# A sample unit's scores one part earlier, and parts ahead of the prompt's value products

**Profiler page.** One profiled execution on the slowest core, in us unless ns is written; L12 is line 12 of the kernel. 1 busy time (PEld: TensorE's weight loads), 2 busy tenths in 40 slices (PEclk: granted clock), 3 DMA queues, 4 the chain that ended last, 5 costly groups with the idle time before them and its releaser, 6 DMA issues.

```text
span 3351.5 us, 74457 instructions; the slowest of 8 cores (3317.0 to 3351.5 us)
## 1 busy us (share of the span) xinstructions
PE 2914.5 (87%) x24824; PEld 1648.3 (49%) x24824; DVE 1958.5 (58%) x3474; ACT 1344.1 (40%) x2026; POOL 516.3 (15%) x468
## 2 busy tenths in 40 slices
PE   1888888888678788888888888889999999999997
PEld 0555555555355555454555555444444444444444
DVE  0666676666676666557667666543555555455444
ACT  1454454444355444444555454332232332332321
POOL 3011111111212211111011010031120220210300
PEclk8999999999899899999999999989999999999999
DMA  9789997887986996587345353348344244253253
GB/s 168 136 160 168 163 172 160 159 155 133 212 146 110 166 122 112 87 155 137 73 83 107 65 112 74 73 145 215 120 146 151 104 167 146 75 189 125 86 192 117
DMA packets 166442, 451.10 MB, mean 135 GB/s; under 512 B 25795, under 2 KB 78275, under 8 KB 148779
## 3 DMA queue, kind: packets, MB, share of 16 engines
q0 software_dynamic: 75616, 196.37, 36.9%
q1 hardware_dynamic: 90463, 249.97, 24.5%
HBM read 578.28 MB, written 74.96 MB: 195 GB/s over the span
## 4 chain that ended last, share of the span: by engine, by line
PE 70%; issue 10%; DVE 10%; DMA 6%; ACT 3%; DVEq 1%; SPq 0%; ACTq 0%; POOL 0%; another core or an unknown queue 0%; POOLq 0%
PE ps_pair L489 38%; PE ps_pair L859 9%; PE ps_pair L709 5%; DMA sb_Xb<-pool,sb_ptT 3%; PE ps_pair L745 3%; PE ps_one L771 2%; PE ps_pair L623 2%; PE ps_pair L599 2%; DVE sb_smx L1548 2%; PE ps_one L639 1%; PE ps_one L760 1%; DVE sb_TG L1533 1%; DMA sb_ptT<-pt 1%; PE ps_pair L502 1%; PE ps_pair L750 1%
## 5 line engine op out<-in xcount | busy, mean ns | idle before, releaser
L489 PE MATMUL ps_pair<-sb_h2Tb,sb_w_fs 128*128 128x512 bf16 (+1 forms) x3040 | 630.9, 370 | 7.7 <-DVE sb_aT L1262 3.4
L1840 POOL DMA_INDIRECT sb_Xb<-pool,sb_ptT x256 | 243.0, 949 | 1662.2 <-PE ps_pair L599 485.8
L489 PEld LDWEIGHTS ps_pair<-sb_h2Tb,sb_w_fs 128*128 128x128 bf16 x3040 | 290.7, 99 | 342.8 <-issue 16.7
L1449 DVE TENSOR_REDUCE sb_mx<-ps_pair 128x1 f32<-128x512 f32 (+2 forms) x576 | 331.6, 617 | 71.0 <-PE ps_pair L599 46.1
L1125 ACT ACTIVATE sb_Ps<-ps_pair,sb_sm_n 128x1024 bf16<-128x1024 f32 (+1 forms) x136 | 145.4, 1069 | 516.3 <-DVE sb_sm_n L1550 291.6
L1136 ACT COPY sb_XT<-ps_pair 128x1024 bf16<-128x1024 bf16 x256 | 259.1, 1013 | 208.7 <-PE ps_pair L709 156.8
L709 PE MATMUL ps_pair<-sb_ident,sb_Xb 128*128 128x128 bf16 x4096 | 284.6, 224 | 66.6 <-ACT sb_Ps L1125 25.9
L1095 ACT ACTIVATE sb_PTb<-ps_pair 128x1024 bf16<-128x1024 f32 x320 | 286.6, 898 | 95.4 <-PE ps_pair L623 48.9
L859 PE MATMUL ps_pair<-sb_w_f,sb_aT 128*128 128x512 bf16 x1452 | 318.8, 379 | 0.1
L1262 DVE TENSOR_TENSOR sb_aT<-sb_SIL,ps_pair 128x512 bf16<-128x512 f32 (+1 forms) x198 | 127.0, 643 | 325.0 <-ACT sb_SIL L1229 321.4
L709 PEld LDWEIGHTS ps_pair<-sb_ident,sb_Xb 128*128 128x128 bf16 x4096 | 249.8, 100 | 96.6 <-issue 80.6
(11 more groups left out here) (208 smaller groups left out, 4136.4 us busy)
## 6 DMA issues: line engine op xcount, KB each, us to landing
sb_w_fs<-w_d SPq DMA_DIRECT2D x95, 1024.0 KB, 6.0
sb_xr<-xpT SPq DMA_DIRECT2D x64, 256.0 KB
sb_R<-xp SPq DMA_DIRECT2D x32, 512.0 KB, 4.5
yp<-sb_R SPq DMA_DIRECT2D x32, 512.0 KB, 4.9
w_d<-w_ff POOLq DMA_DIRECT2D x22, 512.0 KB
hT_d<-sb_hT SPq DMA_DIRECT2D x8, 1024.0 KB
sb_wq<-w_ada POOLq DMA_DIRECT2D x32, 256.0 KB
sb_hT<-hT_d SPq DMA_DIRECT2D x8, 1024.0 KB
```

What stands on the lines that cost most here:

```text
L489: m = h.matmul(o, lhs(kc), rhs(kc), start=kc == 0, stop=kc == KC - 1)
L1449: out(h.tensor_reduce(out=x[:, t, d:d + 1], in_=src[:, 0:w], axis=AX.X, op=ALU.max), "mx", j, t, d)
L1840: h.indirect_dma_start(out=Xb[m % NXB][:, :], out_offset=None, in_=pool_d[g][:, :], in_offset=bass.IndirectOffsetOnAxis(ap=ptT[0:NPG, 2 * ...
```

**Old kernel.**

| what | value |
|---|---|
| time, median of 3 executions | 3353.04 us (3348.85 to 3675.72) |
| the profiled execution's own time | 3353.0 us |
| its span, slowest of 8 cores | 3351.5 us (3317.0 to 3351.5) |
| TensorE busy, share of the span | 2914.5 us, 87% |
| VectorE busy, share of the span | 1958.5 us, 58% |
| ScalarE busy, share of the span | 1344.1 us, 40% |
| 900 to 2120 us: TensorE busy | 1032.59 of 1220 us |
| 900 to 2120 us: VectorE busy | 786.23 of 1220 us |
| 900 to 2120 us: ScalarE busy | 581.97 of 1220 us |
| 900 to 2120 us: mean granted TensorE clock | 0.96 |

**Task.**

```python
def prompt_attention(q_nope, q_rope, c_kv, k_rope, w_ukv):
    ...
    def block(args):
        qi, i = args
        s = jnp.einsum('bqhd,bkhd->bhqk', qi, k, preferred_element_type=jnp.float32) * ATTN_SCALE
        qpos = i * Q_BLOCK + jnp.arange(Q_BLOCK)
        s = jnp.where(kpos[None, :] <= qpos[:, None], s, -jnp.inf)
        p = jax.nn.softmax(s, axis=-1).astype(v.dtype)
        return jnp.einsum('bhqk,bkhv->bqhv', p, v)
...
def sample_attention(q_nope, q_rope, c_new, kr_new, cache_kv_latent, cache_k_rope, layer, page_table, w_ukv):
    ...
    def step(carry, pid):
        m, l, acc = carry
        c = cache_kv_latent[layer, pid]
        kr = cache_k_rope[layer, pid]
        s = scores(c, kr)
        m_new = jnp.maximum(m, jnp.max(s, -1))
        corr = jnp.exp(m - m_new)
        p = jnp.exp(s - m_new[..., None])
        acc = acc * corr[..., None] + jnp.einsum('bhtk,bkl->bhtl', p, c.astype(f32))
        return (m_new, l * corr + jnp.sum(p, -1), acc), None
```

**Change tried.** In the attention stage (units from `FIRST_LATE` on) a unit's scores, their maximum and their exponential move from the fourth part into the third, ahead of the transposes of the last unit's weights. The last unit's value product stays in the fourth part. And in the loop of the prompt's attention, on TensorE and VectorE, the yield, at which parts are put in, stands ahead of the value product and of the normalisation of a head instead of behind them. No instruction of arithmetic is added or removed.

```diff
@@ shared
     Y_PRE = 16
     Y_ATT = Y_PRE + len(blks)
 
+    FIRST_LATE = (H_PROJ - PRE) // 4 + 1
+
@@ pe_program, attention
                     if k in ADA_AT:
                         gate_rows(ADA_AT[k])
+                if k < len(blks):
+                    yield
                 if k >= 2:
                     values(k - 2)
                 if k >= 3 and blks[k - 3] == ((j3 := blks[k - 3][0]), last_block(j3)) and heads[j3][1] == NH - 1:
                     out_transposes(heads[j3][0])
-                if k < len(blks):
-                    yield
@@ pe_program, part
             if k % 4 == 2:
+                if i >= FIRST_LATE and more:
+                    sample_scores(i + 1)
                 sample_weights(i)
             elif k % 4 == 3:
-                if more:
+                if i < FIRST_LATE and more:
                     sample_scores(i + 1)
                 sample_values(i)
@@ act_program, part
-                elif k % 4 == 3:
+                elif k % 4 == (2 if i >= FIRST_LATE else 3):
                     sample_weights(i + 1)
@@ dve_program, part
             if k % 4 == 2:
+                if i >= FIRST_LATE and more:
+                    sample_max(i + 1)
                 sample_weights(i)
             elif k % 4 == 3:
-                if more:
+                if i < FIRST_LATE and more:
                     sample_max(i + 1)
                 sample_values(i)
```

**Effect.** Change in run time: +0.8%.

The changed kernel takes 3385.27 us (median of 7, 3373.59 to 3726.76) against 3359.96 us of the kernel before on the same chips. The ratio is 1.008, with a 95% interval of 1.0049 to 1.0111: 0.8% slower, about 27 us. The profiled execution's slowest core, core 5, spans 3383.5 us against 3351.5 us before (core 0). Executions in which one die ran at a lower clock are left out of every ratio here, but stand in the medians and are the upper ends of the ranges.

A forecast was written before the change was run, and what follows sets the result against it. TensorE was taken to bound the joint loop, mostly idling for scores' banks. From 3353 us, 17 us won less 8 us lost gave net -9 us; with a few more from value-product order, 3342 us, between 3316 and 3370 us.

The forecast's parts named there:

- the order of the value products: Joint loop: value products standing after the parts may give a few us more than the net -9 us.
- What bounds the stage: Joint loop of prompt attention and sample units: TensorE sets the pace, busy for 1032.6 of 1220 us.
- most of its idle time is one kind of wait: TensorE waits for a scores' PSUM bank pair, freed after maximum and exponential; largest waits 25.5 and 24.5 us.
- Where the gate products meet the scores' banks nothing is won: Gate products: 1.02 us of work behind the scores replaces 1.06 us, so the 24.5 us wait stays.
- 17 us won at the page transposes: Page transposes: about 1 us more work ahead of each 1.5 us wait takes 17 us off 25.5 us.
- The failed step: Later weights copy on VectorE and page copies needed sooner: a tenth of a microsecond on 76 units, 8 us.
- The way to the other side: VectorE's weights copy a microsecond late in most of 76 units adds 60 us; with 17 us won, 3396 us.

**Why the prediction was wrong.**

The forecast was 3342 us, 11 us under the 3353 us that it set out from (9 us by its terms and a few more for the order of the value products), between 3316 and 3370 us. The kernel takes 3385.27 us against 3359.96 us, 0.8% or about 27 us slower. Point by point:

**What bounds the stage: right.** TensorE sets the pace in the joint loop of the two attentions. The loss of about 29 us on the slowest core is idle time of TensorE there (all its waits: 188.8 us before, 218.7 us after), at the same busy time (1087.8 and 1088.4 us). But "most of its idle time is one kind of wait" was too much: waits for the exponential, the last step before the banks of a unit's scores come free, were 61.4 of the 188.8 us, a third.

**Where the gate products meet the scores' banks nothing is won: right.** The change put 1.02 us of other work behind the scores where 1.06 us had stood, so this wait was to stay as it was. It was 24.5 us before and is 26.0 us after. That the equal cover is the reason is not shown: with both value products behind the scores, 1.47 us, it is 24.6 us, hardly less.

**17 us won at the page transposes: the wait went, the time did not come back.** The argument was that the unit's value product, 1.06 us, now stands ahead of the page transposes, needs no bank of the ring, and so covers a wait of 25.5 us. All waits for the exponential did fall, from 61.4 to 34.6 us. But cover must be work that can run. The value product needs the copy of its turned weights, and this copy had been moved behind the maximum of the next scores on VectorE, that is into the same chain as the wait it was to cover. In one unit of the changed kernel's trace (core 5) the copy ends at 1702.08 us and the exponential at 1702.45 us, and TensorE stands for 1.29 us at the value product.

**The failed step: the late copy of the turned weights, and the page copies needed one part sooner, were put at 8 us together, a tenth of a microsecond on each of 76 units.** Waits for the copy of the weights rose from 13.7 to 66.0 us, by 52 us; at the value product alone from 0.6 us to 44.9 us in 32 waits, 1.4 us each. Waits for the page copies rose from 38.6 to 51.9 us, by 13 us. The way to the other side that the prediction named was this copy, priced at 3396 us, and in kind it is what happened; it was left outside the stated range although the durations were at hand. In the unit of the trace just named, the transposes end 0.6 us behind the scores. Maximum, 1.23 us, small updates and copy, 0.69 us, make the value product wait until 2.7 us behind the scores. The prompt's value product, scores and row maxima that TensorE has in between end 1.7 us behind them.

**The order of the value products: "may give a few more" was too small.** With the parts ahead of the prompt's value products and nothing else the kernel takes 3316.53 us against 3346.23 us, ratio 0.992, a gain of 0.8%. With the scores' move and nothing else it takes 3401.86 us, ratio 1.0169. The two ratios multiply to 1.009, and the full change measured 1.008. The forecast netted two small numbers, 17 and 8; the truth is the net of two large ones.

**The main cause of the measured outcome.** It is the move of a unit's scores one part ahead: alone it makes the kernel 1.7% slower, while the other half of the change makes it 0.8% faster. By the waits, most of the loss is this. The move tore the scores from the last unit's value product, which had stood right behind them and filled TensorE while maximum and exponential freed the banks. What came in its place either is shorter or waits for the same chain: exponential and copy of the weights together cost 75.1 us of waits before, 100.6 us after (61.4 + 13.7 and 34.6 + 66.0). On the mean of the eight cores they went from 82.6 to 101.5 us, 19 of the 27 us that all waits grew; waits for the copies of the pages grew by 11 us, and the others shrank a little.

That the time does not come back with the late copy alone was shown by taking it away, though the transposes, 0.61 us, then leave their place behind the scores too. Where the weights are turned and copied ahead of the scores in the same part, waits for the copy are 2.6 us, but waits for the exponential 90.3 us, and the ratio is 1.0206. Where they are turned two parts ahead, it is 1.0267. That work behind the scores counts was shown from there: putting only the value product back behind the early scores brings 3442.12 us down to 3371.86 us, ratio 1.0042.

**What stays open.** How much of the loss the missing cover explains. That last kernel has the cover back and no late copy, and it is still 1.2% above the one with only the parts ahead of the prompt's value products, in which the scores stand a part later; the full change is 1.6% above it. So only 0.4 of the 1.6% came back. Its waits for the copies of the pages are 47.4 against 31.3 us, 16 of the 31 us between the two sums of waits (198.4 and 167.8 us), so that scores closer behind the pages probably cost a share as well; but turning the weights next to the pages and an empty fourth part differ too, and no run takes these apart. Why the parts ahead alone gain 0.8% is only partly seen: on the mean of the eight cores waits fell by 14 us (184.2 to 169.8), and TensorE's busy time for the same work by 18 us (1075.7 to 1057.4), at a granted clock of 0.97 to 0.98 against 0.96 to 0.97.

**What to carry to other kernels.**

When work is moved ahead of a wait to cover it, follow that work's own inputs: if they come from the engine that the wait is for, and are queued behind its work there, the wait changes its name and nothing is won. Before two steps are pulled apart, look at what the second one was hiding for the first, and add up what can really run there. Here that sum foretold the waits for the exponential in two kernels, but their times came out 0.3% and 0.7% above the ranges, the first of them within its noise: time won at one wait came back in part at others. And split a change of two parts before judging it: one half was worth 0.8%, the other cost 1.7%.

**What the runs showed of the hardware.**

The slow kernels lost time twice, by waits and by slower products. TensorE's clock, full at 2.4 GHz and half of that at its lower level, is granted from 900 to 2100 us at a mean of 0.97 to 0.98 of full on the eight cores with parts ahead alone, 0.95 to 0.96 after the full change, and 0.92 to 0.93 with VectorE's copy of the weights ahead of the maximum; on the profiled core the engine's waits in the stage are 167.8, 218.7 and 273.7 us. Busy time of TensorE for the same work rises as the clock falls, 1064.3, 1088.4 and 1123.1 us (some 100 records of the last are missing from the trace, so it is a little more). Between the first two kernels that is 51 us of waits and another 24 us of slower products. The stretch with parts ahead alone, core 5:

```profile
897.00:2132.00 1235.00, 1064.33 (x11481) 644.28 (x11480) 816.56 (x1608) 606.81 (x848) 176.25 (x205) 0.97 0.64 115
```

And with the copy first, core 4:

```profile
901.00:2304.00 1403.00, 1123.12 (x11350) 667.37 (x11457) 824.56 (x1606) 603.87 (x846) 178.66 (x205) 0.92 0.58 101
```

The sum of the waits does not settle the clock. With the weights turned ahead of the scores in the same part the waits are 218.9 us, as many as after the full change, and yet the clock over the whole stage is 0.94 against 0.96 and TensorE is busy for 1116.0 us, 28 us longer, for the same work (29 us on the mean of the eight cores). Its stretch, core 7:

```profile
891.00:2228.00 1337.00, 1116.02 (x11458) 660.08 (x11457) 823.59 (x1606) 604.44 (x846) 178.38 (x205) 0.94 0.60 106
```

And between the kernel before and the full change the waits grow by 30 us while the busy times stay the same (1087.8 and 1088.4 us).
